# Row norms by scaled rows and plain turns, and per-layer gates in five products on other banks

### What is the reference?

```python
def rms_norm(x, gain):
    xf = x.astype(jnp.float32)
    return xf * lax.rsqrt(jnp.mean(xf * xf, axis=-1, keepdims=True) + NORM_EPS) * gain
...
for i in range(DEPTH):
    if i < N_A_LAYERS:
        mix = gated_deltanet(rms_norm(h, attn_norm[i]), ...)
    else:
        kv = rms_norm(h, kv_norm) @ w_kv                     # shared K/V, once
        mix = stick_breaking_mixer(rms_norm(h, attn_norm[i]), k_shared, v_shared, ...)
    h = h + mix
    h = h + hierarchical_moe(rms_norm(h, moe_norm[i]), ...)
    gate = jax.nn.sigmoid(rms_norm(h, ple_norm[i]) @ ple_w_gate[i])
    emb = p[i] @ ple_w_proj[i]
    h = h + gate * emb
return rms_norm(h, final_norm)
```

### Which lines change?

- Norms 0 and 3: the rows are multiplied by 1/rms into `xh` (VectorE, the last three blocks of the second tokens on ScalarE), a few blocks at a time, and TensorE turns the pieces with plain transposes; the diagonal is gone.
- The gates go to banks 4, 5, 6, 7 and 4 again, in five products: the fourth is cut to 384 columns and the rest of 128 is a product of its own. In layer 0 the first tokens' turns of norm 3 stand on TensorE between the third and the fourth product.
- `raw_flip` begins with the first tokens' blocks when these are added up, without waiting for the second tokens (but for the last two blocks).
- The second tokens' sum of squares for norms 3 and 6 is taken in halves, the first on ScalarE ahead of the last gate products; in the last norm ScalarE and VectorE each finish half of the second tokens.
- Several semaphores of the delta-rule steps are folded into two counters (left out below).

```diff
@@ -36,6 +36,7 @@
 SB_BANKS = (0, 5, 6, 7)
 EMB_BANKS = (0, 1, 2, 7)
 PLE = 256
+GATES = ((0, 0, 512, 4), (0, 512, 512, 5), (1, 0, 512, 6), (1, 512, 384, 7), (1, 896, 128, 4))
 EPS = 1e-6
 BIG = 1e30
 LEVELS = [1 << n for n in range(7)]
...
@@ -274,6 +274,11 @@
         gate = scr[:, 1024:3072].rearrange("p (n q) -> p n q", n=4)
         fin_gain = region[:, 0:D]
         fin_out = region[:, D:3 * D].rearrange("p (c n) -> p c n", c=TT)
+
+        def gate_part(i):
+
+            at, width = GATES[i][1:3]
+            return gate[:, 2 * GATES[i][0] + at // HALF, at % HALF:at % HALF + width]
 
         def gu_slot(s):
 
@@ -354,7 +359,7 @@
             if name[:2] == "go":
                 return sem("gdn_out_done"), 4
             if name[:2] == "pg":
-                return sem("ple_gate_done"), 4 * int(name[2]) + int(name[4]) + 3
+                return sem("ple_gate_done"), 5 * int(name[2]) + (3, 5)[int(name[4])]
             if name[:2] == "pp":
                 return sem("h_tile"), 6 + 6 * int(name[2])
             if name == "kv":
@@ -512,7 +517,10 @@
             for j in range(4):
                 c, half = divmod(j, 2)
                 cols = slice(HALF * half, HALF * half + HALF)
-                sp.wait_ge(sem("fin_ready"), j + 1)
+                if j == 2:
+                    sp.wait_ge(sem("fin_act"), 1)
+                else:
+                    sp.wait_ge(sem("fin_ready"), min(j + 1, 3))
                 sp.dma_start(out[0].rearrange("(c p) d -> p c d", p=P)[:, c, cols], fin_out[:, c, cols]
                              ).then_inc(sem("out_stored"), 16)
             sp.wait_ge(sem("out_stored"), 4 * 16)
@@ -545,7 +553,13 @@
 
                 for c in range(TT):
                     pool.wait_ge(sem(f"sums{c}"), n + 1)
-                    rsqrt(rstd[:, c:c + 1], stat[:, c:c + 1], 1.0 / D, 1, sem("norm_rstd"))
+                    dst = rstd[:, c:c + 1]
+                    if c and n in (3, 6):
+                        pool.wait_ge(sem("sums2"), n // 3)
+                        link(pool.tensor_scalar(dst, stat[:, 1:2], stat[:, 2:3], EPS, ALU.add, ALU.add))
+                        pool.tensor_tensor(dst, dst, half_neg[:, 0:1], ALU.pow).then_inc(sem("norm_rstd"), 1)
+                    else:
+                        rsqrt(dst, stat[:, c:c + 1], 1.0 / D, 1, sem("norm_rstd"))
 
             pool.wait_ge(sem("mask_set"), 10)
             norm_scale(0)
@@ -632,8 +646,15 @@
                     act.activation(dst[:, 2 * b + 1, :], bank[b][:, T:2 * T], ACT.Copy,
                                    scale=gains[:, gain, 2 * b + 1:2 * b + 2]).then_inc(sem("xT_act"), 1)
 
+            def scale_rows(n):
+
+                act.wait_ge(sem("norm_rstd"), 2 * n + 2)
+                act.activation(xh[:, 1, 5:], h[:, 1, :].rearrange("p (q k) -> p k q", k=KT)[:, 5:], ACT.Copy,
+                               scale=rstd[:, 1:2]).then_inc(sem("turn_act"), 1)
+
             act.preload_act_table_set(exp_ln)
             norm_sum(0)
+            scale_rows(0)
             act.wait_ge(sem("gain_landed"), 16)
             norm_gain(0, 0, xT)
 
...
@@ -741,7 +762,7 @@
             act.wait_ge(sem("small_landed"), 11 * 16)
             for layer in range(2):
                 if layer == 1:
-                    norm_sum(3)
+                    scale_rows(3)
                     norm_gain(3, 6, xkvT)
                     norm_gain(3, 3, xT)
                     for c in range(TT):
@@ -883,41 +904,49 @@
                 norm_sum(n)
                 norm_gain(n, n, xT)
                 act.wait_ge(sem("norm_rstd"), 2 * n + 2)
-                for j in range(4):
-                    act.wait_ge(sem("ple_gate_done"), 4 * layer + j + 1)
-                    act.activation(gate[:, j, :], bank[j][:, :], ACT.Sigmoid, scale=rstd[:, j // 2:j // 2 + 1]
+                for i, (c, at, width, b) in enumerate(GATES):
+                    act.wait_ge(sem("ple_gate_done"), 5 * layer + i + 1)
+                    act.activation(gate_part(i), bank[b][:, 0:width], ACT.Sigmoid, scale=rstd[:, c:c + 1]
                                    ).then_inc(sem("gate_ready"), 1)
-            norm_sum(6)
+                    if i == 2:
+                        act.wait_ge(sem("gate_added"), 2 * layer + 1)
+                        act.activation(xh[:, 1, 0:4].rearrange("p k q -> p (k q)"), h[:, 1, 0:HALF], ACT.Square,
+                                       scale=D ** -0.5, accum_out=stat[:, 2:3]).then_inc(sem("sums2"), 1)
+            act.wait_ge(sem("gained"), 1)
+            act.wait_ge(sem("norm_rstd"), 14)
+            act.activation(fin_out[:, 1, 0:HALF], gate[:, 0, :], ACT.Copy, scale=rstd[:, 1:2]
+                           ).then_inc(sem("fin_act"), 1)
 
 
         @block.tensor
         def _(pe):
-            def turn_tiles(n, src, tile_ready):
+            def raw_flip(n):
+
 
                 for c in range(TT):
-                    pe.wait_ge(*tile_ready[c])
+                    pe.wait_ge(sem("h_tile"), 2 * n - 1 + c)
                     for k in range(KT):
+                        if n in (2, 5) and not c and k == 6:
+                            pe.wait_ge(sem("h_tile"), 2 * n)
                         col = T * (k % 2) + P * c
-                        ins = pe.transpose(bank[k // 2][:, col:col + P], src(c, k), ident[:, :])
+                        ins = pe.transpose(bank[k // 2][:, col:col + P], h[:, c, k:D:KT], ident[:, :])
                         if c == 1 and k % 2:
                             ins.then_inc(sem("norm_flip"), 1)
 
-            def norm_flip(n):
-
-                for c in range(TT):
-                    pe.wait_ge(sem("diag_ready"), TT * (0, 3).index(n) + c + 1)
-                    for k in range(KT):
-                        col = T * (k % 2) + P * c
-                        ins = pe.matmul(bank[k // 2][:, col:col + P], h[:, c, k:D:KT], diag[:, c, :],
-                                        start=True, stop=True)
-                        if c == 1 and k % 2:
-                            ins.then_inc(sem("norm_flip"), 1)
-
-            def raw_flip(n):
-
-
-                early = 2 * n if n in (2, 5) else 2 * n - 1
-                turn_tiles(n, lambda c, k: h[:, c, k:D:KT], ((sem("h_tile"), early), (sem("h_tile"), 2 * n)))
+            def norm_flip(n, c):
+
+                turn = (0, 3).index(n)
+                for k in range(KT):
+                    if not c and k % 4 == 0:
+                        pe.wait_ge(sem("turn_ready"), 4 * turn + k // 4 + 1)
+                    elif c and k in (0, 2):
+                        pe.wait_ge(sem("turn_ready"), 4 * turn + k // 2 + 3)
+                    elif c and k == 5:
+                        pe.wait_ge(sem("turn_act"), turn + 1)
+                    col = T * (k % 2) + P * c
+                    ins = pe.transpose(bank[k // 2][:, col:col + P], xh[:, c, k, :], ident[:, :])
+                    if c and k % 2:
+                        ins.then_inc(sem("norm_flip"), 1)
 
             def wait_turned(n, k, kv=False):
 
@@ -940,7 +969,8 @@
                 pe.matmul(bank[7][:, :], ones[:, :], ones[:, :].unsqueeze(1).broadcast_to([P, 4, P]),
                           start=True, stop=True)
             pe.wait_ge(sem("mask_set"), 10)
-            norm_flip(0)
+            norm_flip(0, 0)
+            norm_flip(0, 1)
             g_all = decay[:, 3, :]
 
             def head(pair, kind, i, c):
...
@@ -1143,7 +1173,7 @@
                     ins.then_inc(sem("oT_flip_done"), 1)
             for layer in range(2):
                 if layer == 1:
-                    norm_flip(3)
+                    norm_flip(3, 1)
                     wait_chunk(pe, "kv")
                     for c in range(TT):
                         by_token(bank[4 + c][:, 0:256], xkvT, chunk("kv")[:, :, 256:512], c, sem("kv_done"),
@@ -1426,11 +1456,15 @@
 
                 n = 2 + 3 * layer
                 raw_flip(n)
-                for j in range(4):
-                    c, half = divmod(j, 2)
+                for i, (c, at, width, b) in enumerate(GATES):
+                    half = at // HALF
                     wait_chunk(pe, f"pg{layer}.{half}")
-                    by_token(bank[j][:, :], xT, chunk(f"pg{layer}.{half}"), c, sem("ple_gate_done"),
-                             wait=None if j else lambda k: wait_turned(n, k))
+                    if i == 3 and layer == 0:
+                        norm_flip(3, 0)
+                    elif i == 4:
+                        pe.wait_ge(sem("gate_ready"), 5 * layer + 1)
+                    by_token(bank[b][:, 0:width], xT, chunk(f"pg{layer}.{half}")[:, :, at % HALF:at % HALF + width], c,
+                             sem("ple_gate_done"), wait=None if i else lambda k: wait_turned(n, k))
 
 
         @block.vector
@@ -1453,19 +1487,28 @@
                                                 gains[:, gain, 2 * b + k:2 * b + k + 1], None, ALU.mult)
                     ins.then_inc(sem("xT_dve"), 1)
 
-            def norm_diag(n):
-
```

(101 more changed lines are left out.)

### Where does the old version spend its time?

One profiled execution on the slowest core, in us unless ns is written; L12 is line 12 of the kernel. 1 busy time (PEld: TensorE's weight loads), 2 busy tenths in 40 slices (PEclk: granted clock), 3 DMA queues, 4 the chain that ended last, 5 costly groups with the idle time before them and its releaser, 6 DMA issues.

```text
span 956.4 us, 13877 instructions
## 1 busy us (share of the span) xinstructions
PE 906.2 (95%) x5129; PEld 573.8 (60%) x5129; DVE 352.6 (37%) x861; ACT 266.9 (28%) x534; POOL 80.0 (8%) x157
## 2 busy tenths in 40 slices
PE   8999898997999999999997989999999999999986
PEld 6787777655556555555554478874665555555542
DVE  2484656527247222222224220351642222222233
ACT  2333243423224222122222123560522222222221
POOL 5000000000010101010000000130010110101000
PEclk9998899999999999999999999999899999999998
DMA  9815110322067999999999963200479999999911
GB/s 312 306 59 176 39 50 1 141 91 88 1 257 287 422 421 420 420 421 421 422 422 369 400 245 138 94 1 0 176 311 419 421 421 420 422 421 422 406 50 44
DMA packets 60148, 247.68 MB, mean 259 GB/s; under 512 B 10720, under 2 KB 19648, under 8 KB 35392
## 3 DMA queue, kind: packets, MB, share of 16 engines
q1 hardware_dynamic: 60096, 246.98, 64.7%
HBM read 245.92 MB, written 1.05 MB: 258 GB/s over the span
## 4 chain that ended last, share of the span: by engine, by line
PE 84%; DVE 7%; ACT 5%; issue 2%; POOL 1%; DMA 0%; DVEq 0%; POOLq 0%; ACTq 0%
PE bank L1313 24%; PE bank L1338 12%; PE bank L934 11%; PE bank L1349 7%; PE bank L963 6%; PE bank L1214 3%; PE bank L1130 2%; PE bank L976 2%; PE bank L1055 2%; PE bank L911 2%; PE bank L1279 2%; PE bank L1068 2%; PE bank L1322 1%; DVE moe_w L1508 1%; PE bank L1165 1%
## 5 line engine op out<-in xcount | busy, mean ns | idle before, releaser
L1313 PE MATMUL bank<-moe_w,scr 128*64 128x256 f32 x1344 | 152.9, 380 | 0.1
L1313 PEld LDWEIGHTS bank<-moe_w,scr 128*64 128x64 f32 x1344 | 96.7, 137 | 59.7 <-issue 18.5
L963 PE MATMUL bank<-xT,wring 128*128 128x256 f32 x384 | 94.3, 387 | 0.1
L1844 DVE SCALAR_TENSOR_TENSOR xh_part<-bank,row_w,xh_part 128x512 fp32r<-128x512 f32 x64 | 48.1, 751 | 113.6 <-PE bank L1349 68.7
L1338 PE MATMUL bank<-moe_w,scr 128*64 128x512 f32 x352 | 84.3, 599 | 4.5 <-DVE xh_part L1844 3.2
L934 PE MATMUL bank<-wring,xT 128*128 128x512 f32 x192 | 84.1, 599 | 0.1
L827 ACT ACTIVATE scr<-bank 64x256 f32<-64x256 f32 x64 | 24.2, 379 | 203.3 <-PE bank L1313 203.3
L1349 PE MATMUL bank<-xh_part 128*128 128x512 f32 x256 | 76.2, 419 | 3.1 <-DVE xh_part L1844 3.1
L845 ACT ACTIVATE xh_part<-bank,row_w 128x512 fp32r<-128x512 f32 x64 | 44.1, 688 | 116.3 <-PE bank L1338 62.2
L963 PEld LDWEIGHTS bank<-xT,wring 128*128 128x128 f32 x384 | 69.9, 193 | 8.7 <-issue 0.9
L1313 PE MATMUL bank<-wring,scr 128*64 128x256 f32 x640 | 73.0, 381 | 0.0
(11 more groups left out here) (284 smaller groups left out, 1136.3 us busy)
## 6 DMA issues: line engine op xcount, KB each, us to landing
moe_w<-in_moe_w_gate_dram SPq DMA_DIRECT2D x44, 1024.0 KB, 15.9
moe_w<-in_moe_w_up_dram SPq DMA_DIRECT2D x44, 1024.0 KB, 18.0
moe_w<-in_moe_w_down_dram SPq DMA_DIRECT2D x44, 1024.0 KB, 20.9
wring<-in_moe_w_gate_dram SPq DMA_DIRECT2D x20, 1024.0 KB, 16.9
wring<-in_moe_w_up_dram SPq DMA_DIRECT2D x20, 1024.0 KB, 19.0
xT<-in_moe_w_down_dram SPq DMA_DIRECT2D x10, 1024.0 KB, 20.0
wring<-in_moe_w_down_dram SPq DMA_DIRECT2D x10, 1024.0 KB, 22.1
wring<-in_gdn_w_in_dram SPq DMA_DIRECT2D x8, 1024.0 KB, 11.6
```

Source lines behind the costliest of these rows:

```text
L963: ins = pe.matmul(bank[j % 2][:, 0:T], chunk(source)[:, k, col:col + P], xT[:, k, :], start=(k == 0), stop=(k == KT - 1))
L1313: ins = pe.matmul(bank[4 + x][o:o + 64, 0:FE], rows, w[:, a, k, :], start=(k == 0), stop=(k == KT - 1), skip_group_check=True)
L1844: dve.scalar_tensor_tensor(out=y_low, in0=bank[7][:, :], scalar=row_w[:, x:x + 1], in1=y_high[:, a, :].bitcast(F32), op0=ALU.mult, op1=ALU ...
```

### How fast was the old version?

| | before |
|---|---|
| median of 3 runs (lowest, highest) | 955.99 us (955.96, 956.34) |
| the profiled execution, own time | 958.11 us |
| its span in the profile | 956.4 us |
| TensorE's mean granted clock, of 2.4 GHz | 0.981 |
| TensorE busy (matmul) | 906.2 us, 95% |
| VectorE / ScalarE / GpSimd busy | 352.6 / 266.9 / 80.0 us |
| chain that ended last, by engine | PE 84%, DVE 7%, ACT 5%, issue 2%, POOL 1% |

### What was predicted before the run?

TensorE was taken to set the time, with ScalarE, VectorE and GpSimd after the last gate product. Savings of 4.5 + 3 + 0.8 + 0.7 = 9.0 us gave 947.0 us, range 944.5 to 950.5.

### Did it help?

Faster: a run takes 1.0% less time than it did.

| | before | after |
|---|---|---|
| median, four runs each (lowest, highest) | 956.16 us (955.96, 960.85) | 947.43 us (946.08, 948.52) |
| ratio, 95% interval | | 0.9896 (0.9862 to 0.9931) |
| profiled execution, own time; its span | 958.11; 956.4 us | 946.08; 944.4 us |

The medians differ by 8.7 us. The profiled pair differs by 12.0 us, because the execution profiled before was one of the longer ones and the one after the shortest; what the pair says of one place is good, its sum is too large.

What follows compares the result with a forecast made beforehand.

Steps and rivals of the forecast that it cites:

- two prices read from the trace: Norm turns: sixteen diagonal matmuls took 7.86 us, 0.49 each; sixteen plain transposes 2.76 us, 0.17 each; turns shrink by 5.1 us.
- Start: First norm: turns shrink by 5.1 us, first turn begins about 0.4 us later, second tokens wait for pieces; 4.5 us saved.
- The warning that the next product might reach its weights before they land: At the kernel's start: the next product may reach its weights or small inputs before they land; no separate size given.
- What follows simply shifts.: After the changed places: expert weights keep their triggers, so later work was expected to shift, giving 947.0 us.
- Between the layers: Second norm place, ahead of the K/V: net about 3 us saved, with 0.4 from the earlier raw turns in each layer.
- the fifth product's price: Gate products: 128 columns cost about 3.4 us, where a quarter of a 512-column product is 1.7; cut adds 1.7 us.
- The open stretch behind the last product: Between layers: sigmoid, multiply, add shrink from 2.1 to some 0.8 us; sum, power, scaling stand open, some 2.5 us.
- The early turns between the gate products: Between layers: first tokens' turns move ahead of the fourth gate product and add 1.4 us to TensorE.
- Earlier raw turns: Ahead of each layer's gates: raw turns start earlier, 0.4 us saved in each layer; 0.8 in the sum.
- End: After the last gate product: cut costs 1.7 us, short pieces, half sum and half final multiply return about 2.5; net 0.7.
- The strongest way to slower: New TensorE gaps at start and between layers leave its clock at half, eating all gain, near 958 us; slower 0.02.

### Why was the prediction right, and where it was not?

The forecast was 947.0 us and the kernel took 947.43. The main cause is as forecast: TensorE is on the path at the start and between the layers (behind layer 0's gate products, ahead of the shared K/V), and there the 16 turns of a norm shrank from 7.9 us to 2.5 at the start and to 3.0, partly at the lower clock, between the layers. With the start's turns changed alone the kernel took 951.92 us against 955.58, with the border's turns alone 952.3 against 955.88: 3.66 and 3.58 us, 7.2 of the 8.7 us measured (each ratio is uncertain by some 0.27%, 2.6 us; the traces give 4.6 and 3.2, though 2.0 of the 3.2 went again in that profile, in K/V products at the lower clock). The remaining 1.5 us are smaller than this uncertainty, and no run divides them. In the two profiled executions, 12.0 us apart, the start gives 4.9, the raw turns (the plain transposes of `h` ahead of each layer's gates, which now begin earlier) 1.1, the border with the K/V products behind it 3.6, the end 1.3 and layer 1's gates 0.1; the other 0.95 lie in the experts of layer 0 and go with the granted clock; no edit touches them. The folded semaphores show nothing: from the first product to the first add behind layer 0's mixer it is 263.4 us in both. That 947.0 lies so near is in part luck, as terms wrong in opposite directions stand behind it.

**Why a turn shrinks.** The forecast took two prices read from the trace (0.49 us for a diagonal turn, 0.17 for a transpose) and named no mechanism. With packed rows turned by ordinary float32 matmuls a turn took 0.22 us. The diagonal matmul loaded as weights every eighth column of `h`, 32 bytes apart, at 336 ns a load, where packed blocks load in 192 ns. A second sign: the diagonal turns took 7.86 us at the start with the clock at 2.4 GHz, and 7.90 us between the layers, though the mean granted clock was 0.78 there; their pace was not the array's:

```profile
556.40:564.10 7.70, 7.70 (x32) 7.70 (x33) 1.16 (x3) 2.48 (x6) 0.74 (x2) 0.78 1.02 380
```

(the kernel before: the stretch in us, its length, the busy us and instructions of TensorE, of its weight loads, of VectorE, ScalarE and GpSimd, then the granted clock, the DMA share and GB/s). The Trainium skill (SBUF — State Buffer, the note on cachelines under Door 1: The DMA port swizzle) says that a read which goes to a new 16-byte line with each access pays a penalty, and that float32 may stride by up to four elements for free; here the stride is eight, and the 336 against 192 ns agree. The same stride costs a transpose much less: ten transposes of strided blocks ahead of the last gates took 1.39 us at full clock, 0.14 each, with loads of 188 ns where packed ones took 140. Why a matmul's loads lose more is open. What is left of a turn's saving is the transpose: 0.11 us against 0.22 for a packed matmul, twice as fast. The Trainium skill (TensorE: Matmul & The Clock Gate, Terms) gives transpose mode as 4 times faster for FP32; here it was 2 times, and the measurement decides.

**Start, forecast 4.5 us.** Near: 4.9 us in the trace of the whole change and 4.6 in that of the start alone, less than the 5.1 that the two prices of a turn alone would give. The path now runs through the second tokens: their sum, power and scaling (1.28 us) and behind these only their last six turns (0.87 us). The warning that the next product might reach its weights before they land did not come true.

**"What follows simply shifts."** Right. With the start changed alone, the K/V products and the last sigmoid both come 4.67 us earlier than before, the first product 4.64.

**Between the layers, forecast 3 us net.** From layer 0's first gate product to the first K/V product the trace went from 38.85 us (525.45 to 564.30) to 34.51 us, 4.3 less; the K/V products behind then ran 0.8 us longer at the lower clock, so 3.6 us are left. The size is near, but not by its terms. Those listed come to some 2.2 us (the diagonal's 7.9 less 1.4 for eight transposes, less 1.7 for the cut, 1.4 for the early turns and 2.5 for sum, power and scaling, plus 1.3 from shorter element-wise work). About 3 is reached only with the 0.4 us of the earlier raw turns in each layer, and the sum counts these once more as 0.8. Two terms were wrong in opposite directions:

- **The step that failed is the fifth product's price.** The prediction said that 128 columns cost about 3.4 us and that the cut adds 1.7 us to TensorE. The 384- and 128-column products took 6.96 us, the whole one of 512 took 6.88: the cut adds 0.08. It came from a misread row: the product "with 16 columns" has 16 columns of weights and moves 256 columns of tokens, so its 3.56 us are the price of 256 moving columns, like that of the other row read (3.46 us), and not a floor. A record that moved 128 columns took 0.11 us (16 of them 1.78, in packed turns by matmuls), one that moved 256 took 0.22 (16 of them 3.56).
- **The open stretch behind the last product was counted too short.** Sigmoid, multiply, add, sum, power, scaling and turns were put at some 4.7 us and took 5.84. Sum, power and first scaling took 3.1 us (548.70 to 551.82) where 2.5 were forecast, and the second tokens' last six turns 1.54 us at the lower clock.
- The early turns between the gate products were put at 1.4 us and took 0.87; 0.17 us for a transpose had been read from strided blocks in a stretch whose mean granted clock was 0.71. They bring nothing: with these turns moved behind the last product, the gates were 0.9 us shorter and the stretch behind did not grow.

**Earlier raw turns, forecast 0.4 us in each layer.** Right where the clock was full: ahead of the last gates, from the first add behind the experts to the first gate product, it took 5.20 us with the border's turns alone changed, which leaves the raw turns as before, and 4.80 with the whole change but the last gate product left in one piece. The two profiled executions give 0.77 us in layer 0 (5.56 to 4.79) and 0.36 in layer 1 (6.21 to 5.85), with the clock mixed in: three of these four stretches had a mean of 0.71 to 0.85.

**End, forecast 0.7 us.** From the end of the last gate product to the end of the span the trace shows 1.3 us less (8.2 to 6.9). Again the cut cost nothing, where 1.7 us had been set against it. Of the 2.5 us that the short pieces should return, 1.1 came from sigmoid, multiply and add, and some came back as cost: the two last halves are now ready together, and their stores are issued one behind the other, at 941.3 and 941.7 us; 3.1 us pass from the end of the last operation to the end of the span (941.27 to 944.4), where it was 2.45 (953.95 to 956.4).

**The strongest way to slower** named a clock left low by the new gaps. It did fall after the gap between the layers, at 0.58 from 551.0 to 553.2 us, and cost 1.4 us there (0.67 on the turns, 0.77 on the K/V), not nine. At the start the granted clock stayed at 1.00.

### What carries over to other kernels?

Before folding a scale into a turn by a diagonal matmul, look at how the turned tensor lies: if the blocks are strided, scaling them into packed blocks on another engine and transposing those was 0.11 against 0.49 us a turn here. The scaling does not hide wholly: done in pieces it left 1.28 us on the path, where the diagonal took 0.2 to 0.3. Read a matmul's price from the columns that move, not from the width of its weights (a record that moved 256 columns took 0.22 us, with 16 columns of weights or 128), and cut the last product before a chain of element-wise work unevenly: the cut cost 0.08 us and shortened the chain by 1.1. Work put "early" on an engine that will stand idle later anyway is only a delay, of 0.9 us here.

### What did the runs show of the hardware that was not expected?

The same kernel differs from run to run by more than some of the parts compared here: the kernel before from 950.6 to 960.9 us, the changed one from 946.1 to 948.5. In the profiles this goes with stretches in which TensorE is granted 1.2 GHz, which come at different places in different executions. The layer-1 expert stage (from the last add of the attention's output to the first add behind the last expert) took 242.3 us in four of the seven profiles, those of the kernel before and of the changed one among them, and 240.6 us in the other three; no edit touches the instructions there. The lower clock lasted longer in the former (the changed kernel, then the one with its last gate product left whole, around the routing ahead of the experts; stretch and length in us, busy us and instructions of TensorE, of its weight loads, of VectorE, ScalarE and GpSimd, then the granted clock as a share of 2.4 GHz, the DMA share and GB/s):

```profile
667.00:675.00 8.00, 8.00 (x21) 4.42 (x21) 5.49 (x30) 5.41 (x5) 0.52 (x1) 0.57 0.77 324
675.00:680.00 5.00, 5.00 (x23) 2.88 (x21) 2.99 (x13) 1.29 (x3) 0.00 (x0) 1.00 0.00 0
```

```profile
662.00:670.00 8.00, 7.59 (x55) 6.27 (x54) 3.41 (x6) 5.14 (x8) 0.74 (x2) 1.00 0.64 245
670.00:675.00 5.00, 5.00 (x11) 2.24 (x11) 4.11 (x22) 4.56 (x4) 0.53 (x1) 0.66 1.02 429
```

Of the 12.0 us between the profiled executions of the kernel before and the changed one, 0.95 us lie in the layer-0 expert stage (241.10 against 240.15 us), where only the kernel before had such a stretch; no edit touches that stage. Differences of a microsecond could therefore be read only from the stages of the traces, not from the totals.
